# A hybrid decoder layer on eight cores: 65 chunks laid over meta tokens and text together, each core's region freely aligned

**Profile.** One profiled execution on the slowest core, in us unless ns is written; L12 is line 12 of the kernel. 1 busy time (PEld: TensorE's weight loads), 2 busy tenths in 40 slices (PEclk: granted clock), 3 DMA queues, 4 the chain that ended last, 5 costly groups with the idle time before them and its releaser, 6 DMA issues.

```text
span 2281.6 us, 64795 instructions; the slowest of 8 cores (2187.4 to 2281.6 us)
## 1 busy us (share of the span) xinstructions
PE 1730.7 (76%) x26844; PEld 1069.2 (47%) x26844; DVE 1355.5 (59%) x2223; ACT 1300.8 (57%) x2535; POOL 589.5 (26%) x1009
## 2 busy tenths in 40 slices
PE   0587787787877777777776267888658999999897
PEld 0255555556665555555555133444324444444453
DVE  2666856766666776677666334454337657574663
ACT  2577877776766676656764166544136355453541
POOL 0331331332222222122211013343742022121221
PEclk9798888787877878877787568999779999999998
DMA  5001101100000000000000532441867010202011
GB/s 181 32 25 40 39 4 39 40 3 13 21 23 23 23 25 7 23 23 26 7 7 7 172 116 55 102 107 41 134 135 144 28 65 29 83 10 93 21 45 39
DMA packets 60594, 117.07 MB, mean 51 GB/s; under 512 B 7232, under 2 KB 35648, under 8 KB 60288
## 3 DMA queue, kind: packets, MB, share of 16 engines
q1 hardware_dynamic: 29760, 92.84, 11.8%
q0 software_dynamic: 30528, 19.90, 6.4%
HBM read 110.72 MB, written 21.89 MB: 58 GB/s over the span
## 4 chain that ended last, share of the span: by engine, by line
PE 40%; ACT 20%; DVE 19%; issue 9%; POOL 5%; DMA 4%; SPq 1%; ACTq 0%; DVEq 0%; POOLq 0%
PE pall L564 10%; PE pall L1819 7%; PE pall L600 5%; PE pall L1807 4%; PE pall L1324 3%; POOL actT L1999 2%; PE pall L1390 2%; ACT NL L900 2%; PE pall L622 2%; POOL wu L1293 2%; ACT hd L1874 2%; ACT cA L1874 2%; DVE t L1006 2%; DMA albuf<-w_in 1%; DVE TT L1031 1%
## 5 line engine op out<-in xcount | busy, mean ns | idle before, releaser
L1807 PE MATMUL pall<-u2T,wu 128*128 128x512 bf16 (+1 forms) x1760 | 361.3, 363 | 4.0 <-DVE cA L1952 2.2
L564 PE MATMUL pall<-uT,w_in_bf 128*128 128x256 bf16 (+2 forms) x1552 | 261.3, 328 | 8.3 <-DVE S L1067 5.5
L1807 PEld LDWEIGHTS pall<-u2T,wu 128*128 128x128 bf16 x1760 | 169.0, 98 | 170.9 <-issue 14.4
L564 PEld LDWEIGHTS pall<-uT,w_in_bf 128*128 128x128 bf16 x1552 | 155.3, 107 | 103.5 <-issue 44.7
L1819 PE MATMUL pall<-w_dn_bf,actT 128*128 128x512 bf16 x792 | 174.9, 383 | 12.5 <-POOL actT L1999 6.7
L1874 ACT ACTIVATE cA<-pall,cb,cw 128x510 f32<-128x510 f32 (+1 forms) x110 | 78.8, 734 | 174.1 <-PE pall L1807 133.4
L900 ACT ACTIVATE NL<-pall 128x1024 bf16<-128x1024 f32 x172 | 166.4, 1020 | 12.4 <-PE pall L600 11.5
L844 ACT ACTIVATE tmp<-pall,pc 128x256 f32<-128x256 f32 (+2 forms) x194 | 100.0, 528 | 127.2 <-PE pall L564 124.6
L1141 POOL COPY carry<-tmp 128x1 f32<-128x1 f32 x194 | 36.3, 187 | 526.8 <-ACT tmp L844 525.8
L600 PE MATMUL pall<-NL 64*64 64x64 bf16 (+1 forms) x6192 | 136.9, 200 | 39.9 <-ACT kf L918 14.2
L600 PEld LDWEIGHTS pall<-NL 64*64 64x64 bf16 x6192 | 123.9, 117 | 71.7 <-issue 71.0
(11 more groups left out here) (241 smaller groups left out, 4137.6 us busy)
## 6 DMA issues: line engine op xcount, KB each, us to landing
xb<-xl SPq DMA_DIRECT2D x43, 512.0 KB, 4.0
hb<-hmid SPq DMA_DIRECT2D x37, 512.0 KB, 3.3
wu<-w_up POOLq DMA_DIRECT2D x176, 64.0 KB, 3.1
xbc<-xl SPq DMA_DIRECT2D x20, 512.0 KB, 9.1
hmid<-xrc SPq DMA_DIRECT2D x19, 512.0 KB, 3.8
out<-hb SPq DMA_DIRECT2D x18, 512.0 KB, 2.6
w_dn_bf<-w_down POOLq DMA_DIRECT2D x22, 256.0 KB, 15.6
kbuf<-w_in SPq DMA_DIRECT2D x4, 896.0 KB, 6.2
```

The lines of the kernel that those rows point to most:

```text
L564: ins = e.matmul(b[:, 0:W], w_in[:, dk, cc * 128:(cc + 1) * 128], uT[:, dk, 0:W], start=(dk == 0), stop=(dk == 7))
L1807: ins = e.matmul(bm[:, 0:W], wu[fc][:, dk, wo:wo + 128], u[:, dk, 2:2 + W], start=(dk == 0), stop=(dk == 7))
```

**Starting point.**

| | before |
|---|---|
| median of 3 runs | 2290.72 us (2283.85 to 2337.82) |
| profiled execution, its own time | 2283.03 us |
| its span, slowest core (core 5) | 2281.6 us |
| spans of cores 0 to 3 | 2234.5, 2280.8, 2254.7, 2189.0 us |
| spans of cores 4 to 7 | 2239.4, 2281.6, 2247.0, 2187.4 us |
| granted clock of cores 0 to 3 | 0.868, 0.849, 0.836, 0.828 |
| PE busy, core 5 | 1730.7 us, 76% |
| DVE busy | 1355.5 us, 59% |
| ACT busy | 1300.8 us, 57% |
| POOL busy | 589.5 us, 26% |
| chain that ended last | PE 40%, ACT 20%, DVE 19%, issue 9%, POOL 5%, DMA 4% |

**Reference program.**

```python
h = jnp.concatenate([meta, x], axis=1)            # (2, 16 + 8192, 1024)
u = rms_norm(h, norm1_w[layer])
p = u @ w_in[layer]
y_rwkv = rwkv7_mixer(p[..., :RWKV_IN], ...)       # scan over all tokens, state 8 x 64 x 64
y_attn = swa_mixer(p[..., RWKV_IN:], ...)         # window 128, sinks, 16 meta keys
h = h + jnp.concatenate([y_rwkv, y_attn], axis=-1) @ w_out[layer]
u = rms_norm(h, norm2_w[layer])
h = h + conv_ffn(u, w_up[layer], conv_w[layer], conv_b[layer], w_down[layer])
return h[:, N_META:]

def conv_ffn(u, w_up, conv_w, conv_b, w_down):
    hid = u @ w_up                                # 1024 -> 2 * 2816
    hid = hid * conv_w[0] + shift_right(hid, 1) * conv_w[1] + shift_right(hid, 2) * conv_w[2] + conv_b
    gate, val = jnp.split(hid, 2, axis=-1)
    return (jax.nn.silu(gate) * val) @ w_down
```

**Patch.** The stream of 16 meta and 8192 text tokens (8208) is cut into four regions that end at tokens 3072, 5272, 6932 and 8208. Each core's full chunks are aligned to the end of its region, with 24, 18, 13 and 10 of them, and the earlier chunks are counted backwards from there: 0, 24, 42 and 55. What the first full chunk holds ahead of the region's start serves as the halo. All full chunks go through the FFN. In its first block the first `SKIP` columns (14, 102, 2 and 2 for the four quarters) are left out of the up projection, the convolution and the gate, and the activations there are set to zero. The two-column matmuls, their copies on ScalarE and the edge sums of block 0 go. The host builds tables of the first two chunks and the offsets of inputs and outputs to match.

```diff
-SPLIT = ((0, 24), (24, 18), (42, 13), (55, 9))
-FFN_BLOCKS = ((4, 4, 4, 4, 4, 4), (4, 4, 4, 3, 3), (4, 3, 3, 3), (3, 3, 3))
+FULLS = (24, 18, 13, 10)
+ENDS = (3072, 5272, 6932, STREAM)
+OWN_FROM = (16,) + ENDS[:3]
+BEFORE = tuple(-(-(ENDS[q] - 128 * FULLS[q]) // 128) for q in range(4))
+FFN_BLOCKS = ((4, 4, 4, 4, 4, 4), (4, 4, 4, 3, 3), (4, 3, 3, 3), (4, 3, 3))
...
-        NCH = HALO_CH + 1 + OWN
+        NCH = HALO_CH + FULL
+        SKIP = max(OWN_FROM[Q] - 2 - (ENDS[Q] - 128 * FULL), 0) // 2 * 2
         prefix = ([HALO_CH % 4] if HALO_CH % 4 else []) + [4] * (HALO_CH // 4)
-        sizes = prefix + ([1] if OWN % 2 == 0 else []) + [2] * ((OWN + 1) // 2)
+        sizes = prefix + [1] * (FULL % 2) + [2] * (FULL // 2)
...
-        CSB = [(KV_CH + 4 * i, min(4, OWN + 2 - 4 * i)) for i in range((OWN + 5) // 4)]
+        CSB = [(KV_CH + 4 * i, min(4, FULL + 1 - 4 * i)) for i in range((FULL + 4) // 4)]
...
-        H_ORDER = [("n", ci) for ci in range(1 + NB[0])]
+        H_ORDER = [("n", ci) for ci in range(NB[0])]
...
             def up(qi, fc):
                 u = u2T[qi % 2]
-                W = 128 * NB[qi]
+                W, lo = 128 * NB[qi], first_col(qi)
...
-                    if qi == 0:
-                        if gv == 0:
-                            bh = ringR.take(q, ("hh", fc), (f_hc, fc))
-                        for dk in range(8):
-                            ins = e.matmul(bh[:, 2 * gv:2 * gv + 2], wu[fc][:, dk, wo:wo + 128], u[:, dk, 0:2], start=(dk == 0), stop=(dk == 7))
-                        if gv == 1:
-                            p_hh.done(ins, fc)
                     bm = ringR.take(q, ("up", qi, fc, gv), (f_cv, (qi, fc, gv)))
                     for dk in range(8):
-                        ins = e.matmul(bm[:, 0:W], wu[fc][:, dk, wo:wo + 128], u[:, dk, 2:2 + W], start=(dk == 0), stop=(dk == 7))
+                        ins = e.matmul(bm[:, lo:W], wu[fc][:, dk, wo:wo + 128], u[:, dk, 2 + lo:2 + W], start=(dk == 0), stop=(dk == 7))
...
             def tap(qi, fc):
-                if qi == 0:
-                    ins = e.activation(out=edge[:, fc::NFC, 0:2], in_=ringR["hh", fc][:, 0:4].rearrange("p (g t) -> p g t", g=2), func=AF.Copy)
-                    f_hc.done(ins._wait_ge(*p_hh[fc]), fc)
...
+                    if qi == 0:
+                        f_c0.done(e.activation(out=edge[:, col, 4:6], in_=m[:, W - 2:W], func=AF.Copy), (qi, fc, gv))
+                        continue
...
             def conv(qi, fc):
+                lo = first_col(qi)
...
-                    ins = e.scalar_tensor_tensor(out=b[:, 2:W], in0=m[:, 1:W - 1], scalar=cw[:, w + 1:w + 2], in1=a[:, 2:W], op0=ALU.mult, op1=ALU.add)
+                    ins = e.scalar_tensor_tensor(out=b[:, lo + 2:W], in0=m[:, lo + 1:W - 1], scalar=cw[:, w + 1:w + 2], in1=a[:, lo + 2:W], op0=ALU.mult, op1=ALU.add)
...
+            f_ea.done(e.memset(actT[:, :, 0:SKIP + 2], 0.0), 0)
-            for ci in range(1 + NB[0]):
+            for ci in range(NB[0]):
                 norm(ci)
...
-                    if fc == NFC - 1:
+                    if fc == NFC - 1 and qi > 0:
                         edge_sums(qi)
```

More of the change, by code:

```diff
@@ L14 @@
 W_ = 256
-MAX_OWN = 24
-SPLIT = ((0, 24), (24, 18), (42, 13), (55, 9))
-FFN_BLOCKS = ((4, 4, 4, 4, 4, 4), (4, 4, 4, 3, 3), (4, 3, 3, 3), (3, 3, 3))
-NTOK = 66 * 128
+STREAM = 16 + 8192
+MAX_FULL = 24
+FULLS = (24, 18, 13, 10)
[3 more added lines that the diff above has]
+FFN_BLOCKS = ((4, 4, 4, 4, 4, 4), (4, 4, 4, 3, 3), (4, 3, 3, 3), (4, 3, 3))
+NTOK = (1 + max(BEFORE[q] + FULLS[q] for q in range(4))) * 128
 NRB = 14
@@ L146, in build_program @@
     grd_d = dram("guard", [128, 392])
-    out_d = dram("out", [MAX_OWN * 128, D], kind="ExternalOutput")
-    hmid_d = dram("hmid", [(MAX_OWN + 1) * 128, D], kind="Internal")
-    y_d = dram("yspill", [(MAX_OWN + 1) * 128, 512], BF16, kind="Internal")
+    out_d = dram("out", [MAX_FULL * 128, D], kind="ExternalOutput")
+    hmid_d = dram("hmid", [MAX_FULL * 128, D], kind="Internal")
+    y_d = dram("yspill", [MAX_FULL * 128, 512], BF16, kind="Internal")
     def alloc(stack):
@@ L316, in quarter @@
     def quarter(Q):
-        FIRST, OWN = SPLIT[Q]
-        HALO_CH = FIRST
+        FULL = FULLS[Q]
+        HALO_CH = BEFORE[Q]
         KV_CH = HALO_CH - 1
-        OWN0 = HALO_CH + 1
-        NCH = HALO_CH + 1 + OWN
+        NCH = HALO_CH + FULL
+        SKIP = max(OWN_FROM[Q] - 2 - (ENDS[Q] - 128 * FULL), 0) // 2 * 2
         prefix = ([HALO_CH % 4] if HALO_CH % 4 else []) + [4] * (HALO_CH // 4)
-        sizes = prefix + ([1] if OWN % 2 == 0 else []) + [2] * ((OWN + 1) // 2)
+        sizes = prefix + [1] * (FULL % 2) + [2] * (FULL // 2)
         SBS = [(sum(sizes[:i]), n) for i, n in enumerate(sizes)]
@@ L328, in quarter @@
         NQ = len(NB)
-        assert sum(NB) == OWN and SBS[-1][0] + SBS[-1][1] == NCH
+        assert sum(NB) == FULL and SKIP < 126 and SBS[-1][0] + SBS[-1][1] == NCH
         sems = []
@@ L1219, in rwkv_sp @@
                 kept += 1
-            for ci in range(OWN + 1 - NY, OWN + 1):
+            for ci in range(FULL - NY, FULL):
                 q.wait_ge(*st_y[ci % NY][ci])
@@ L1283, in var_of @@
         def var_of(ch):
-            return 0 if ch == HALO_CH else (1 if ch == OWN0 else 2)
+            return 0 if ch == HALO_CH else (1 if ch == HALO_CH + 1 else 2)
         EARLY_WU, LATE_WU = 6, 10
@@ L1694, in attn_sp @@
                 st_h[ci % 3].done(e.dma_start(out=hmid_d[ci * 128:(ci + 1) * 128, :], in_=xrc[ci % 3][:, :]), ci)
-                if ci + NY <= OWN:
+                if ci + NY < FULL:
                     load_y(ci + NY)
                 more(ch)
-            for ci in range(OWN - 2, OWN + 1):
+            for ci in range(FULL - 3, FULL):
                 q.wait_ge(*st_h[ci % 3][ci])
@@ L1707, in quarter @@
         p_fx, = on("pe_fx", 1)
-        p_hh, p_up, p_dn = on("pe_ffn", 3)
-        f_hc, f_hs, f_c0, f_si, f_es = on("act_ffn", 5)
+        p_up, p_dn = on("pe_ffn", 2)
+        f_c0, f_si, f_es = on("act_ffn", 3)
         f_c1, f_cv, f_a0, f_et, f_ec, f_ea, f_o = on("dve_ffn", 7)
@@ L1718, in quarter @@
         EV_AT = {fc + 1: c for fc, c in TR_AT.items()}
-        B0 = [1 + sum(NB[:qi]) for qi in range(NQ)]
+        B0 = [sum(NB[:qi]) for qi in range(NQ)]
         BLOCK = [qi for qi in range(NQ) for c in range(NB[qi])]
@@ L1728, in ahead, with first_col @@
             return [c for c in at.get(fc, ()) if qi + 1 < NQ and c < NB[qi + 1]]
-        H_ORDER = [("n", ci) for ci in range(1 + NB[0])]
+        def first_col(qi):
+            return SKIP if qi == 0 else 0
+        H_ORDER = [("n", ci) for ci in range(NB[0])]
         for qi in range(NQ):
@@ L1743, in f_cols @@
         def f_cols(ci):
-            if ci == 0:
-                return 0, slice(0, 2), slice(126, 128)
-            qi = BLOCK[ci - 1]
+            qi = BLOCK[ci]
             c4 = ci - B0[qi]
@@ L1857, in evac @@
                 k, cols, src = f_cols(ci)
-                if ci > 0 and BLOCK[ci - 1] >= 2 and ci == B0[BLOCK[ci - 1]]:
-                    q.wait_ge(*p_up[BLOCK[ci - 1] - 2, NFC - 1, 1])
+                if BLOCK[ci] >= 2 and ci == B0[BLOCK[ci]]:
+                    q.wait_ge(*p_up[BLOCK[ci] - 2, NFC - 1, 1])
                 ins = e.activation(out=u2T[k][:, :, cols], in_=ringR["fx", ci].bitcast(BF16).rearrange("p (k t) -> p k t", k=8)[:, :, src], func=AF.Copy)
@@ L1864, in tap @@
                 W = 128 * NB[qi]
+                lo = first_col(qi) + 2
                 if f_last(qi, fc):
                     q.wait_ge(*f_last(qi, fc))
-                if qi == 0:
-                    ins = e.activation(out=edge[:, fc::NFC, 0:2], in_=ringR["hh", fc][:, 0:4].rearrange("p (g t) -> p g t", g=2), func=AF.Copy)
-                    f_hc.done(ins._wait_ge(*p_hh[fc]), fc)
                 for gv in range(2):
@@ L1873, in tap @@
                     m = ringR["up", qi, fc, gv]
-                    ins = e.activation(out=cA2[s][:, 2:W], in_=m[:, 2:W], func=AF.Identity, bias=cb[:, col:col + 1], scale=cw[:, 3 * col:3 * col + 1])
+                    ins = e.activation(out=cA2[s][:, lo:W], in_=m[:, lo:W], func=AF.Identity, bias=cb[:, col:col + 1], scale=cw[:, 3 * col:3 * col + 1])
                     ins._wait_ge(*p_up[qi, fc, gv])
+                    if qi == 0:
+                        f_c0.done(e.activation(out=edge[:, col, 4:6], in_=m[:, W - 2:W], func=AF.Copy), (qi, fc, gv))
+                        continue
                     n = 2 if qi + 1 < NQ and qi % KE < KE - 1 else 1
@@ L1886, in silu @@
                 W = 128 * NB[qi]
+                lo = first_col(qi) + 2
                 s = 2 * ((qi * NFC + fc) % 2)
-                f_si.done(e.activation(out=cB2[s][:, 2:W], in_=cA2[s][:, 2:W], func=AF.Silu)._wait_ge(*f_cv[qi, fc, 0]), (qi, fc))
+                f_si.done(e.activation(out=cB2[s][:, lo:W], in_=cA2[s][:, lo:W], func=AF.Silu)._wait_ge(*f_cv[qi, fc, 0]), (qi, fc))
             q.wait_ge(*ld_cf["end"])
```

(44 more changed lines are left out.)

**Effect.** New time over old: 0.968, so faster.

The changed kernel took 2215.85 us (median of 4 runs, 2213.39 to 2218.59) against 2291.02 us before: ratio 0.968, 95% interval 0.9654 to 0.9706, so 3.2% faster. The prediction said 2204 us in a range of 2186 to 2226 us.

A forecast was written before the change was run, and what follows sets the result against it. The slowest core bounds the kernel: regions priced at about 2160, 2197, 2193 and 2202 likely (2209 at worst), so the last or second sets the end. Forecast 2204 us, range 2186 to 2226; over 2% faster 0.95.

The forecast's parts named there:

- Pricing by region, with the end at the largest: Whole kernel: each region's cores priced separately, all ending within 2160 to 2205 us; the largest result is the new end.
- the second region: Cores 1 and 5, slowest before at 2281.6 us: one full chunk fewer in recurrence and attention, sum 85 us, ending at 2197.
- the third: Cores 2 and 6, from 2254.7 us: seven recurrence pairs become one single and six pairs, 27 us; with 16, 15, 4: 2193.
- The way to miss that the prediction held strongest: Third region: a single costs nearly a pair and its FFN batch was hidden; it ends at 2239 us, or 2255 with lower clock.
- The two-column matmuls: First FFN block, the batch for the two halo columns: removing it saves its 15.1 us busy time on TensorE.
- The skipped columns: Second region's first FFN block: 410 columns computed instead of 512, say 10 us, since ScalarE and VectorE run close behind.
- the norm of the halo chunk: FFN of the second region: one norm fewer, some 4 us.
- The superblock of one: Recurrence: a full chunk run alone costs more than half a 71.6 us pair, put at 40 us.
- The tenth FFN chunk: Last region's FFN: wider matmuls add 21 us and 44 more down matmuls about 10 to 17 us.
- The last region's recurrence: Cores 3 and 7: ten full chunks kept, so no recurrence change was priced.
- The first region: Cores 0 and 4, from 2234.5 us: lose a single, a chunk of attention and the batch, ending at about 2160 us.

**Why the prediction held, and where its steps failed.**

**The main cause.** The kernel took 2215.85 us instead of 2291.02, since the slowest cores have one chunk less to carry. Before, these were the two that own the second region (2281 us), and they had to carry a halo chunk, a whole chunk of 128 tokens ahead of their own, through recurrence and attention for two columns of the FFN. With the free alignment they lose 88 us: 49 in the recurrence (1282.3 to 1233.2), 15 in attention (383.6 to 368.6) and 24 in the FFN (615.4 to 591.1). The kernel gains 75 us and not 88, because the cores of the last region, which had the most slack, now put a tenth chunk through the FFN and end last at 2216 us. With that one chunk's FFN left out they ended at 2185 and 2189 us and the kernel, in that profiled run, at 2203.

**Pricing by region, with the end at the largest: right.** The prediction priced each region by itself, put all ends between 2160 and 2205 us and said that the last or the second region sets the end. Measured in the profiled run: 2182, 2193, 2196 and 2216 us. The last region does set the end, 11 us above that span. The terms inside were less good, and that the sums came close is in part luck. For the second region the forecast was a loss of 85 us, 88 were measured, but its recurrence lost 49 us for 40 and its FFN 24 for 29. For the third, 62 us were forecast (27 in the recurrence, 16 in attention, 19 in the FFN) and 55 measured (30, 19 and 7). The way to miss that the prediction held strongest, a lone superblock that costs nearly a pair and a batch that is hidden, came true in its second half only.

**The two-column matmuls: the step that failed.** The prediction took 15.1 us, the time that this group keeps TensorE busy, off the FFN of every region. Left out of the old kernel, with their copies, they changed the time by a ratio of 0.9992 (0.9965 to 1.0019) and shortened the FFN by 1 to 3 us in the second and the last region. Two reasons, both in the profile. First, their mean of 164 ns is that of matmuls that overlap. A group of eight begins only 0.20 us ahead of the main matmuls that follow it, in the old kernel on core 5:

```profile
1783.15 0.34 PE L1802 MATMUL pall<-u2T,wu 128*128 128x2 bf16 x8
1783.35 1.90 PE L1807 MATMUL pall<-u2T,wu 128*128 128x512 bf16 x8
```

That is 25 ns each, 9 us for all 352. The Trainium skill, page "TensorE: Matmul & The Clock Gate", section "Wait — 56ns, not 53.3ns?", states that the start-to-start time never drops below about 25 ns however few the columns; the trace agrees (25 ns). Second, in the first FFN block VectorE does the gates of that block besides its convolutions, and the norms of the next block, and TensorE runs ahead of it. Without the batch all of TensorE's waits in this stretch rose from 12.3 to 19.5 us, so 7 of these 9 us were hidden; the FFN of that core got 1.6 us shorter. The Trainium skill, page "Perfetto Trace Analysis", section "Optimization Strategy", advises looking for the gaps of the engine in the regime of interest and for what ends them; here the gap ahead of the down projection, ended by VectorE's gate, was there before the change.

**The skipped columns: 10 us forecast, 10 to 17 measured.** With all columns computed the second region's FFN took 608 us instead of 591 in the profiled runs, 17 us; against the mean of six readings with the skip, over three kernels, it is 14 us, and the mean spans over four runs differ by 10. The firm part is the stretch from the first up matmul to the first down matmul, 11 us longer with all columns (101.3 and 90.5 us on core 5). The prediction discounted its 16 us to 10 because ScalarE and VectorE run close behind, and for this stretch that size holds. What is lost behind it, 3 us by the mean, lies within the spread of the readings (480 to 485 us with the skip). The difference to the batch is plain all the same: the skip takes columns from TensorE, ScalarE and VectorE together, and no wait of TensorE grows by more than 1 us with it, while the batch took work from TensorE and small copies from ScalarE, and nothing from VectorE, on which TensorE waited. The FFN's 24 us on these cores are the skip, the norm of the halo chunk ahead of the first block and the batch. For the norm the prediction had 4 us; the first up matmul on core 5 came 25.0 us after the stage began before (1690.4 - 1665.4) and 19.8 us after (1622.8 - 1603.0). With 17 us for the skip 2 us are left for the batch, with 14 us 5.

**The superblock of one: undersized, 40 us forecast, about 50 measured in the second region.** That region lost 49 us of recurrence with it. With its first pair split into two singles its recurrence grew by 28.8 us, which makes 50 us each. A chunk alone thus costs 0.7 of a pair of 72 us there. The other regions give less: the first lost its single too, and 44 us, and the third, which turned a pair into a single, lost 30 us, which makes 42 for the single; the prediction had put it at 45 there and at 40 elsewhere. Two cores with the same program differ by up to 10.6 us in this stage, so the readings do not fit more closely.

**The tenth FFN chunk: oversized, 31 to 38 us forecast, 24 to 27 measured.** With the FFN of that chunk alone left out of the changed kernel, the last region's FFN took 328 us, against 353 in the changed kernel and 355 in the mean of six readings with the chunk. The group means misled again: 386 - 327 = 59 ns per widened matmul and 383 ns per down matmul are durations of matmuls that overlap. The first block's up projection, from its first up matmul to its first down matmul, took 98.8 us with four chunks (1881.8 to 1980.6 on the core of the last region) and 83.0 with three (1879.0 to 1962.0 where the tenth chunk was left out): 16 us, and not 21. The pace in the timeline gives this: the last 128 up matmuls of the block took 28.62 us with 510 columns and 22.90 us with 382 on that core, 45 ns apart, which is 16 us for 352. The narrow ones ran slower here than elsewhere: 320 up matmuls of 384 columns in the last block took 52.16 us, 163 ns each and not 179. The granted clock reads 1.00 there and 0.91 here, but it reads 0.91 in the stretch of the wide ones too, so why the narrow ones lose is open. The rest of that core's 26 us is 2 us for one more norm ahead of the first block, which the prediction did not count, and 8 us from the first down matmul on, where it had 10 to 17. This error and the credit for the batch, on the other side, cancelled, and that was luck. The prediction's terms, 31 to 38 us less 15, make +16 to +23 us for the last region; it wrote 2202 us as likely and 2209 at worst, which is +13 to +20 over 2189 and does not follow from them. Its FFN measured +16.3.

**The last region's recurrence: not in the sum at all.** Its program and data there are the same before and after, yet it ended at 1598.2 and 1599.3 us in the old kernel's profile and 1610.8 and 1607.7 in the new one's, 10.5 us later in the mean. With 1 us of attention this is what the last region has beyond the 16.3 us of its FFN, and so why the kernel came out 12 us over the forecast. The old kernel with the batch left out, again the same recurrence, ended it at 1606.4 and 1617.3 us. So such a shift comes without the new regions too: the same code and data vary by some 19 us over these builds and runs. It is not mere spread between executions either. The last region's cores took 2182 to 2197 us (mean 2189.3) in ten runs of the old kernel (in an eleventh, left out of the mean, one of them took 2210) and 2192 to 2204 (mean 2197.7) in nine of it without the batch, on the same chip, though that one's FFN was 1 to 3 us shorter. In four runs of the changed kernel the mean is 2212.9 us, 24 us over the old one, where the profiled run alone gives 28. What in a build shifts it by some 8 us is open; no run here isolates it. The granted clock does not settle it: over the first 1600 us it reads 0.82 on core 3 and 0.83 on core 7 in the old kernel and 0.82 on both in the other five, and 1% of this stage is 16 us.

**The first region: forecast 2160, measured 2182.** Its FFN lost 8 us where the batch alone had been put at 15, and its recurrence 44 where 40 was put. The largest miss, 13 us, is attention, put at 16: it lost 3 us, where the second and the third region lost 15 and 19. Its last attention tile now holds one chunk, before two, and GpSimd issues the weight loads of the FFN there. After that chunk's own work a row of issues is left, longer than before. GpSimd's timeline of core 0 in the changed kernel:

```profile
1356.18 1.41 POOL L1623 TENSOR_TENSOR pTm<-efm,eall 64x512 bf16<-64x512 f32 x1
1357.40 34.01 POOL L1297 DMA_DIRECT2D wu<-w_up  x64
```

and in the kernel before:

```profile
1417.40 1.68 POOL L1619 TENSOR_TENSOR pTm<-efm,eall 64x512 bf16<-64x512 f32 x1
1418.61 13.09 POOL L1293 DMA_DIRECT2D wu<-w_up  x24
```

From the last store of attention to the FFN's first load it took 32.5 us, before 10.7. At the end of attention every engine waits for the others, and the waits of SyncE's queue on core 0 from 1362 us on show for whom, in the changed kernel and in the kernel before:

```profile
SPq L72 <- POOLq L525: 26.8, 1, 26.8
```

```profile
SPq L68 <- POOLq L521: 4.3, 1, 4.3
```

The queue waited 26.8 us for GpSimd's issues, before 4.3. This is read from the two traces alone and was not isolated by a run. It costs the kernel nothing, as this region ends 34 us early.

**What to carry to other kernels.**

When cores run different shapes of work, price a change per core and take the largest; ask which core with slack pays for it, since that one sets the new end. The busy time of a group is no price: look whether the engine waits anyway in that stage, and take the pitch between neighbours in the timeline rather than the mean duration of small pipelined matmuls. Work that leaves all engines of a chain at once shortened the stretch by what it took from TensorE (11 us here); of work that left only the engine that already waits, 9 us here, 1 to 3 us remained. A difference of some 10 us in one stage is set against several readings, not against one pair.

**What the runs showed that was not expected.**

352 matmuls of two columns, 15.1 us of busy time in the groups, cost next to nothing where TensorE waits on VectorE anyway: ratio 0.9992 without them. And a stage of 1600 us, the same instructions on the same data, ended between 1598 and 1617 us over six builds, and the spans of its cores had means 8 us apart in two kernels whose edit lies behind that stage; a difference of half a per cent between builds of such a program need not come from the edit.
